# A decoder step in which twelve residual weight tiles are built by a negation and an accumulating DMA

## What was changed

For the twelve mixing tiles glu1, sv and u (`added_low`), VectorE's subtraction is gone. ScalarE, right behind the copy of the high part, writes its negative into the low part's place; GpSimd's queue then issues a DMA that adds the raw weights from DRAM to it (512 KB read, in pieces of 512 bytes), and TensorE waits for that DMA. From the eighth mixing tile on, the prepared tiles rotate through three places instead of two; the third, `wp3`, lies in the region of `mid`. SyncE may refill a raw buffer as soon as ScalarE has copied its two tiles. The first two out tiles wait for u3's job. The arithmetic of the other tiles is as before.

```diff
@@ -263,7 +263,8 @@
 
                    [("taps0", [P, NB, DEC, TAPS], F32), ("spare0", [P, 4 * T - TAPS * NB * DEC], F32),
                     ("lng", [P, SGW], F32), ("lnb", [P, SGW], F32), ("straw", [120, 2, CW], F32),
-                    ("taps1", [P, NB, DEC, TAPS], F32), ("spare1", [P, 8 * T - 2 * SGW - 2 * CW - TAPS * NB * DEC], F32)])
+                    ("taps1", [P, NB, DEC, TAPS], F32), ("spare1", [P, 8 * T - 2 * SGW - 2 * CW - TAPS * NB * DEC], F32),
+                    ("wp3", [P, PARTS, KT, P], PDT)])
         rf = views("region_f", [("f", [P, KT, T], F32)],
                    [("ps", [P, MT, 2, HEADS, 4 * 40], F32)],
                    [("wsr", [P, 4, P], F32), ("graw", [NEAR, P], F32), ("grest", [84 - NEAR, P], F32), ("cwraw", [TAPS, CW], F32)])
@@ -313,12 +314,24 @@
 
 
 
+        MIX0 = pl.base["glu0"][0]
+
+        def added_low(J):
+
+            return 4 <= J - MIX0 and J < pl.base["out"][0] and not is_kv(J)
+
+        def mix_step(J):
+
+            return prepared(J) - prepared(MIX0)
+
         NORMED = {"ffn1": ra["ffn_x"], "glu0": rw["mix_x"], "q": ra["q_x"], "ffn2": ra["ffn_x"]}
 
 
 
         def weights(J):
 
+            if added_low(J) and mix_step(J) >= 7:
+                return (rm["wp3"], wp[:, 1], wp[:, 0])[(mix_step(J) - 7) % 3]
             for name, place in NORMED.items():
                 i = J - pl.base[name][0]
                 if i in (1, 4):
@@ -330,6 +343,10 @@
         def last_user(J):
 
 
+            if added_low(J) and mix_step(J) >= 7:
+                return [j for j in range(MIX0, J) if not is_kv(j)][-3] if mix_step(J) > 7 else None
+            if J in (pl.base["out"][0], pl.base["out"][0] + 1):
+                return pl.base["u3"][0]
             for name in NORMED:
                 i = J - pl.base[name][0]
                 if i == 1 or name == "ffn1" and i in (0, 2):
@@ -343,6 +360,7 @@
         filled = sem("filled")
         loaded = [sem(f"loaded{i}") for i in range(RAW)]
         whi, wlo = sem("whi"), sem("wlo")
+        wneg, w_added = sem("wneg"), [sem(f"w_added{i}") for i in range(3)]
         ld_small, ld_cw, ld_ws, ld_bs, ld_ln, ld_st = (sem(f"ld_{x}") for x in ("small", "cw", "ws", "bs", "ln", "st"))
         ld_rest = sem("ld_rest")
         ld_mem, ld_xs, ld_bd = sem("ld_mem"), sem("ld_xs"), sem("ld_bd")
@@ -519,6 +537,28 @@
 
             return J - sum(j < J for j in KV) - sum(j < J for j in GROUPED)
 
+        def lowered(J):
+
+            return prepared(J) - sum(j < J for j in range(pl.jobs) if added_low(j))
+
+        def nth_added(J):
+
+            return sum(j < J for j in range(pl.jobs) if added_low(j))
+
+        def wait_low(pe, J):
+
+            if added_low(J):
+                pe.wait_ge(w_added[nth_added(J) % 3], 16 * (nth_added(J) // 3 + 1))
+            else:
+                pe.wait_ge(wlo, lowered(J) + 1)
+
+        def wait_read(sp, J):
+
+            if added_low(J):
+                sp.wait_ge(whi, prepared(J) + 2)
+            else:
+                sp.wait_ge(wlo, lowered(J) + 2)
+
         def two_before(J):
 
             J -= 2
@@ -663,7 +703,7 @@
                     elif is_kv(before):
                         sp.wait_ge(job_done, before + 2)
                     else:
-                        sp.wait_ge(wlo, prepared(before) + 2)
+                        wait_read(sp, before)
                 if down:
                     for r in range(2):
                         sp.dma_start(raw[:, s % RAW, 4 * r:4 * r + 4].rearrange("p (j q) c -> p j (q c)", j=2), src[:, r])\
@@ -705,9 +745,9 @@
             sp.dma_start(xin[0:NB * DEC, 4], x_s).then_inc(ld_xs, 16)
             load_ffn("ffn1")
             load_static("glu0", 25)
-            sp.wait_ge(wlo, prepared(2 * (o_slab - 1)) + 2)
+            wait_read(sp, 2 * (o_slab - 1))
             sp.dma_start(values[6], cv[6].rearrange("(t p) d -> p t d", p=P)).then_inc(values_in[6][0], 16)
-            sp.wait_ge(wlo, prepared(2 * o_slab) + 2)
+            wait_read(sp, 2 * o_slab)
             sp.dma_start(values[7], cv[7].rearrange("(t p) d -> p t d", p=P)).then_inc(values_in[7][0], 16)
             sp.wait_ge(vs_used, 7)
             sp.dma_start(raw[:, (o_slab + 1) % RAW], static_slab(o_slab + 1)).then_inc(loaded[(o_slab + 1) % RAW], 16)
@@ -809,6 +849,13 @@
             pool.dma_start(lnb[:, :], a["sgu_ln_b"].partition_broadcast(P).rearrange("p l c -> p (l c)")).then_inc(ld_ln, 16)
 
             pool.dma_start(cs_s[0, :, 0:LEFT - DEC, :], a["state_conv"][0, :, DEC:LEFT, :]).then_inc(stored, 16)
+
+            for J in range(MIX0, pl.base["out"][0]):
+                if added_low(J):
+                    n = nth_added(J)
+                    pool.wait_ge(wneg, n + 1)
+                    pool.dma_start(weights(J)[:, 1], static_slab(J // 2)[:, :, (J % 2) * P:(J % 2 + 1) * P],
+                                   accum_op=ALU.add).then_inc(w_added[n % 3], 16)
             pool.wait_ge(sv_b, TT)
             pool.dma_start(cv_p[0, 0, :, :], sv[:, 3]).then_inc(stored, 16)
             pool.dma_start(cv_s.rearrange("l b s c -> (l b s) c"), sv[0:NB * DEC, 4]).then_inc(stored, 16)
@@ -866,6 +913,10 @@
                     act.wait_ge(job_done, last_user(J) + 1)
                 nc.scalar.activation(weights(J)[:, 0], raw[:, s % RAW, :, (J % 2) * P:(J % 2 + 1) * P], ACT.Copy)\
                     .then_inc(whi, 1)
+                if added_low(J):
+
+                    act.wait_ge(whi, prepared(J) + 1)
+                    nc.scalar.activation(weights(J)[:, 1], weights(J)[:, 0].bitcast(F32), ACT.Copy, scale=-1.0).then_inc(wneg, 1)
 
             def copy_job(name, i, dst, cols=None):
 
@@ -1503,7 +1554,7 @@
 
             def prepare(J):
 
-                if is_kv(J) or J >= pl.jobs:
+                if is_kv(J) or J >= pl.jobs or added_low(J):
                     return
                 s = J // 2
                 dve.wait_ge(whi, prepared(J) + 1)
@@ -2272,7 +2323,7 @@
 
                 J, u = pl.base[name][0] + i, pl.base[name][1] + i
                 wait_slot(pe, u)
-                pe.wait_ge(wlo, prepared(J) + 1)
+                wait_low(pe, J)
                 return J, u
 
             def job(name, i, X, need=None):
@@ -2402,7 +2453,7 @@
                 def part(i, t):
                     if t == 0:
                         wait_slot(pe, u + i)
-                        pe.wait_ge(wlo, prepared(J + i) + 1)
+                        wait_low(pe, J + i)
                     job_products(J + i, u + i, half_of(src), t)
```

## The computation

```python
n = rms_norm(h, g_pre)
z = n @ w_in                       # 1024 -> 2048
u, v, a, gate = split(z, 4 x 512)
v = layer_norm(v, sgu_ln_g, sgu_ln_b)
out_a = spatial_gate(u, v, w_s, b_s)          # chunks of 128 positions
glu = a * sigmoid(gate)
c, conv_state = causal_dwconv(glu, conv_left, conv_w, conv_b)   # 31 taps
out_b = silu(layer_norm(c, conv_ln_g, conv_ln_b))
o = concat([out_a, out_b]) @ w_out
h = h + rms_norm(o, g_post)
# memory keys and values: rms_norm(mem) @ w_k, rms_norm(mem) @ w_v, 256 tokens
```

## The kernel as it stood

| | |
|---|---|
| measured, median of 3 | 1576.85 us |
| span of the profiled execution | 1575.3 us |
| TensorE matmul busy | 1556.7 us (99%) |
| VectorE busy | 1256.8 us (80%) |
| ScalarE busy | 829.5 us (53%) |
| GpSimd busy | 387.6 us (25%) |
| residual subtractions (L1510) into wp | 48, 58.3 us, 1217 ns each |
| high-part copies (L867) into wp | 50, 50.7 us, 1058 ns each |
| 620 to 650 us: TensorE, VectorE, ScalarE busy | 30.0, 28.3, 19.3 us |
| 650 to 680 us: TensorE, VectorE, ScalarE busy | 30.0, 30.0, 19.9 us |
| 680 to 700 us: TensorE, VectorE, ScalarE busy | 20.0, 20.0, 9.8 us |
| granted TensorE clock, 560 to 830 us | 1.00 |

### One profiled run, no edit

How to read it: one execution, slowest core, us unless ns; L and a number is a source line. 1 busy time by engine, 2 the same in 40 slices (tenths; PEclk the granted TensorE clock), 3 DMA queues, 4 the chain that set the end, 5 groups by cost and what they waited for, 6 DMA issues and landing times.

```text
span 1575.3 us, 29269 instructions
## 1 busy us (share of the span) xinstructions
PE 1556.7 (99%) x11827; PEld 1508.2 (96%) x11827; DVE 1256.8 (80%) x1662; ACT 829.5 (53%) x1515; POOL 387.6 (25%) x286
## 2 busy tenths in 40 slices
PE   8999999999999999999999999999999999999998
PEld 7999999999999989998999869899999999999998
DVE  5878888988888896999444442698888988898887
ACT  5555465555555575642453333455555555555555
POOL 2122433424334220000010010002243342424333
PEclk9999999999999999999999999999999999999999
DMA  5132323232323331223343442122323232323231
GB/s 184 55 108 81 98 91 107 82 107 81 108 81 108 108 116 63 94 86 122 107 156 135 165 172 97 54 81 81 108 81 108 81 108 81 108 82 106 84 105 61
DMA packets 121462, 159.14 MB, mean 101 GB/s; under 512 B 3646, under 2 KB 98450, under 8 KB 121321
## 3 DMA queue, kind: packets, MB, share of 16 engines
q1 hardware_dynamic: 115744, 138.16, 27.7%
q0 software_dynamic: 5488, 19.10, 3.5%
q10 hardware_dynamic: 96, 0.02, 0.0%
HBM read 152.22 MB, written 5.40 MB: 100 GB/s over the span
## 4 chain that ended last, share of the span: by engine, by line
PE 84%; DVE 11%; ACT 2%; issue 1%; DMA 1%; POOL 0%; DVEq 0%; SPq 0%; ACTq 0%; POOLq 0%
PE slot L2481 59%; PE slot L2266 15%; DVE f L2056 4%; PE slot L2312 2%; PE slot L2294 1%; PE slot L2723 1%; PE slot L2744 1%; PE slot L2780 1%; PE slot L2318 1%; DVE wp L1510 1%; DMA xin<-in_x_sample_dram 1%; DVE f L2063 1%; DVE f L1540 1%; POOL raw L766 0%; PE slot L2411 0%
## 5 line engine op out<-in xcount | busy, mean ns | idle before, releaser
L2481 PE MATMUL slot<-nb,wu 128*128 128x288 f32 x4704 | 635.1, 295 | 0.3 <-ACT slot L1050 0.3
L2481 PEld LDWEIGHTS slot<-nb,wu 128*128 128x128 f32 x4704 | 629.6, 188 | 0.7 <-ACT slot L1050 0.5
L2481 PE MATMUL slot<-mo,wu 128*128 128x288 f32 x2688 | 368.6, 295 | 1.0 <-DVE mo L1598 0.4
L2481 PEld LDWEIGHTS slot<-mo,wu 128*128 128x128 f32 x2688 | 361.1, 188 | 3.4 <-issue 1.1
L766 POOL TENSOR_TENSOR raw<-raw,q 128x512 f32<-128x512 f32 x88 | 134.5, 1529 | 684.6 <-DVE q L1695 509.5
L1704 DVE TENSOR_TENSOR wu<-q,wu 128x1024 fp32r<-128x1024 f32 x86 | 140.5, 1633 | 12.7 <-ACT wu L1014 12.4
L771 POOL TENSOR_TENSOR raw<-raw 128x512 f32<-128x512 f32 x88 | 117.9, 1340 | 126.3 <-DVE wu L1709 126.3
L2266 PE MATMUL slot<-mid,wp 128*128 128x288 f32 x960 | 133.0, 297 | 2.7 <-DVE mid L1530 1.8
L2266 PE MATMUL slot<-n,wp 128*128 128x288 f32 x960 | 134.9, 298 | 0.5 <-DVE n L1530 0.5
L2266 PEld LDWEIGHTS slot<-mid,wp 128*128 128x128 f32 x960 | 128.7, 189 | 6.4 <-DVE mid L1530 3.4
L2266 PEld LDWEIGHTS slot<-n,wp 128*128 128x128 f32 x960 | 129.0, 189 | 3.8 <-DVE n L1530 1.9
(11 more groups left out here) (314 smaller groups left out, 2059.0 us busy)
## 6 DMA issues: line engine op xcount, KB each, us to landing
raw<-in_ffn_w_gate_dram SPq DMA_DIRECT2D x32, 1024.0 KB, 5.3
raw<-in_ffn_w_up_dram SPq DMA_DIRECT2D x32, 1024.0 KB, 5.3
raw<-in_ffn_w_down_dram SPq DMA_DIRECT2D x64, 512.0 KB, 4.1
raw<-in_mix_w_in_dram SPq DMA_DIRECT2D x8, 1024.0 KB, 5.2
kring<-in_cache_mem_k_dram POOLq DMA_DIRECT2D x6, 1024.0 KB, 5.2
raw<-in_xattn_w_k_dram SPq DMA_DIRECT2D x4, 1024.0 KB, 4.7
raw<-in_xattn_w_v_dram SPq DMA_DIRECT2D x4, 1024.0 KB, 4.7
raw<-in_mix_w_out_dram SPq DMA_DIRECT2D x4, 1024.0 KB, 5.0
```

What stands on the lines that cost most here:

```text
L2481: ins = pe.matmul(dst[:, q, 0:HALF], wu[:, p, wi, unit], x[:, xi], start=begins, stop=bool(ends), skip_group_check=not (start and 0 in pairs))
```

## Forecast, written ahead of the run

TensorE, not VectorE, was taken to bound the mixing stage. Stalls of +4 us, -0.9 us for the wait that goes and -0.5 us elsewhere gave +2.6 us: 1579.4 us, range 1575.2 to 1587.5.

## On the chip

About level: a run takes 0.18% more time than it did.

The changed kernel took 1580.62 us (median of 12 runs, 1579.15 to 1583.78) and the kernel before, in the same comparison, 1577.53 us (12 runs, 1576.04 to 1580.37). The ratio is 1.0018, with a 95% interval of [1.0010, 1.0026]: 2.8 us slower by the ratio, 1.6 to 4.1 us by its bounds.

A forecast was written before the change was run, and what follows sets the result against it.

The forecast's parts named there:

- within 0.2%: Whole kernel: time within 0.2% of the kernel before, chance 0.50; slower by over 0.2% had 0.45, faster 0.05.
- TensorE, and not VectorE, bounds the stage: Mixing stage: removing some 14 us of VectorE is worth at most TensorE's 0.9 us wait and perhaps a few tenths.
- The transfer at 6 to 7 us: Accumulating DMA of 512 KB on GpSimd's software queue: 6 to 7 us, taken from that queue's nearest rows.
- The stall at u2: Tile u2: negation ends near 689.5, residual lands near 696, u1's job ends about 692.8; stall of about 3 us.
- may add 1 us: Tile u0, whose slab comes late too: may add a stall of 1 us.
- Most tiles have over 10 us: Mixing tiles: with the third place ScalarE copies one job earlier, so most have over 10 us; late u tiles don't.
- 4 us of stalls: Mixing stage: +4 us for stalls in the sum, from about 3 us at u2 and perhaps 1 us at u0.
- The -0.5 us "elsewhere": Term of the sum for the rest, place not named: 0.5 us won besides the 0.9 us wait that goes.

## Looking back

### Why the prediction was right, and where its steps missed

**The main cause.** The change is slower because each residual now reaches TensorE about 7 us after ScalarE's negation, by an accumulating DMA, where VectorE's subtraction took 1.2 us; the tiles that follow each other closely don't have those 7 us. The stage (from the first transpose of the convolution state to the first out job) lost 3.9 us in stalls (1.58 at weight tile u0, 0.98 at u1, 0.69 at u2 and u3 together, 0.66 at the last glu tiles), lost 0.2 us at the out weights and won 0.7 us back at the convolution. With the negations kept and the DMAs taken out, the stage took 152.56 us against 156.93 us in the changed kernel and 153.56 us before, and the kernel 1575.35 us against 1577.19 us for the kernel before on the same chip. With the same bytes by plain DMAs, so without the addition, the kernel took 1576.65 us. With only the four u tiles returned to VectorE's subtraction, the kernel took 1575.94 us and the stage 153.60 us.

**The time.** 1579.4 us was forecast, as +2.6 us; measured were 1580.62 us, +3.1 us by the medians and +2.8 us [1.6, 4.1] by the ratio. The "within 0.2%" that I gave the highest chance is where the ratio lies (1.0018), though its interval reaches over that bound.

**That TensorE, and not VectorE, bounds the stage** held. The prediction gave the removed 14 us of VectorE at most TensorE's one wait of 0.9 us for the convolution, plus a few tenths. The stretch with that wait became 0.73 us shorter, and without any DMA the stage won 1.0 us (the kernel 1.8 us by its medians, 0.6 to 3.3 us by the interval). The freed time became VectorE's own waiting: its waits for TensorE's u jobs, which did not show before, total 10.4 us in after. The chain of waits through VectorE (lines of the convolution at 4% of the span) had shown only that VectorE was busy without a gap, not that TensorE waited.

**The transfer at 6 to 7 us** held: 7.0 us in the median, 6.8 at the least. But the rows that I took it from were of plain transfers that GpSimd issued within 2 us of each other (571.98 to 573.86 us), and the agreement was partly luck: a plain transfer of the same pieces lands in 5.2 us in the median, and the addition brings the other 1.8 us, 0.66 us of it in GpSimd's issuing instruction (1.54 us instead of 0.88 us). Of an accumulating DMA the Trainium skill ("DMA: Bandwidth & Descriptors", Rules for kernel authors) says that it reads its destination and writes it later; that the plain transfers land 1.8 us sooner agrees with that extra work, though no run here shows the read by itself. The same page (Anatomy of one DMA) gives 2.0 us plus the bytes over 436 GB/s for a transfer of this queue; the estimate from it for 512 KB is 3.2 us. The transfers of 512 KB here don't agree: the fastest plain one took 4.2 us, the fastest accumulating one 6.8 us, and the measurement decides.

**The stall at u2, forecast at about 3 us,** was the mis-sized term. I placed the landing near 696 us, and TensorE started u2 at 695.40. What was wrong was the need: I held u1's end at 692.8 us, its time before, though stalls ahead of it push it back as well. u1 ended near 694.7 us, and u2 stalled about 0.7 us. Counted from the entry into the stage, u1 ended 3.2 us later than before, which is what the stalls ahead of it add up to (0.66, 1.58 and 0.98 us). A stall on one tile is slack for the next.

**u0 at "may add 1 us"** was 1.58 us: ScalarE stood 1.74 us before it could copy this tile at 671.09 us, and its DMA was issued at 673.53. The trace names no releaser for that wait; the copy waits for a slab load, and SyncE had issued the next two from 665.25 us on. Counted from the entry into the stage, the copy came no later than in the kernel before (62.5 us in both), so the new part of the delay is all behind the copy. **u1 was not in the sum** and cost 0.98 us: ScalarE held its copy until 678.57 us. **"Most tiles have over 10 us"** from copy to need held for all tiles but the third glu tile (9.5 us) and the u tiles, and the four tiles between glu and u cost nothing. The third glu tile's transfer was issued at 617.01 us, landed 7.0 us later and was needed near 623.9. The fourth had 11 us from its copy and about 8.9 us from the issue of its DMA at 621.52 us to its need, which a transfer of 7 us would have met; its transfer took 9.3 us beside a slab load that SyncE issued at 620.16 us, 6.3 us sooner than in the kernel before, counted from the entry into the stage. That this load slowed it is likely but not tested by itself. The two tiles cost 0.66 us. Together with u3 the errors cancel: 4 us of stalls forecast, 3.9 us measured. That sum came right by luck, as its largest term, 3 us at u2, was more than four times too large and the others were too small or missing. **The -0.5 us "elsewhere"** was not there; behind the convolution the stage was 0.2 us longer, at the out weights.

**What the order of ScalarE had to do with it.** It would be natural to call ScalarE's late copies the cause, since u1 and u2 could be copied 4.8 and 3.5 us earlier, counted from the entry into the stage. With these two copies moved there, u1 and u2 no longer stalled, but the kernel took 1584.12 us, 7 us over the kernel before: the accumulating transfers of u0 and u1 then overlap with each other and with a slab load that the earlier copy lets SyncE issue between them, they take 11.0 and 11.7 us, and u0 stalls for 6.0 us. The order of ScalarE is thus part of the stalls at u1 and u2, but moving the copies is no cure.

### What to carry to other kernels

Before an engine is relieved, read what the bounding engine waits for: 14 us of VectorE was worth 0.7 to 1.0 us of the stage here, since TensorE waited for it once. An operation moved to a DMA trades busy time for latency (1.2 us of subtraction for 7 us from issue to landing), so count for each tile the time from its operand to its use, chained with the stalls ahead of it, and keep the subtraction for tiles without that slack. Even so little is won: with eight tiles by DMA and the four u tiles by subtraction the kernel was level with the kernel before (ratio 0.9996, 0.9987 to 1.0005). Before a copy is moved forward, look at what else it releases: here it started a slab load as well, and three transfers lay on top of each other.

### What the runs showed of the hardware

- An accumulating DMA of 512 KB in 512-byte pieces took GpSimd 1.54 us to issue and landed 7.0 us after the start of the issue in the median; without the addition it was 0.88 and 5.2 us.
- Two accumulating transfers issued 2.6 us apart, with a 1,024 KB slab load issued between them, took 11.0 and 11.7 us, and the slab load 10.9 us; 7.5 us apart they took 6.8 and 7.2 us. In the changed kernel the last one, issued 3.3 us behind another with a slab load between them, took 10.0 us, and the one ahead of it 6.8 us. No run has two of them issued less than 5 us apart without a slab load in between.
- A stall can cost more than itself: after TensorE had stood for some 6 us, its granted clock was 0.50 (1.2 GHz of 2.4 GHz) from 683 to 687 us, and the job behind the stall took 8.67 us instead of 6.63 us. After the changed kernel's stalls of 0.7 to 1.6 us it stayed at 1.00. The Trainium skill ("TensorE: Matmul & The Clock Gate", Part 1) has the clock follow how busy the engine was before, with half rate as the lower state; these rows agree.
